# One decoder-block kernel for eight cores: the stages run into each other, and the attention's first work moves under the projection's end

## The chip, the cores and the metric
The kernel runs on the 8 cores of one Trainium2 chip (four cores on each of its two dies) as one program per core. The metric is the device time of one execution in microseconds (us), that of the slowest core. Each core has TensorE (PE in the rows, its weight loads as PEld), VectorE (DVE), ScalarE (ACT), GpSimd (POOL) and SyncE (SP), which here issues nearly all transfers; each works its own instructions in order, and they wait for each other through semaphores.

## What is computed
A decoder block over 512 tokens and 2,048 channels in float32, all of it conditioned on a vector c:

```python
mod = silu(c) @ w_ada + b_ada                      # 2048 x 12288: shift, scale, gate, twice
h = rms_norm(x, norm1_g) * (1 + scale1) + shift1
proj = h @ w_in                                    # Fox q, k, v, forget; NSA q, six k/v, gates
fq, fk, nq, k_slc, k_win = rms-normalised by head  # nq, k_slc, k_win also rotated (rope)
o_fox = softmax(fq k^T * s + c_q - c_k, causal) v  # 8 heads, c = cumsum(log sigmoid(forget))
k_cmp, v_cmp = silu(windows of 32 tokens @ w1) @ w2
o_nsa = g0 * attend(k_cmp, v_cmp) + g1 * attend(selected) + g2 * attend(window)   # 8 heads
x = x + gate1 * (concat(o_fox, o_nsa) @ w_out)
x = x + gate2 * (square(relu(h2 @ w_up)) @ w_down) # h2 from x as h above; w_up 2048 x 8192
```

## The kernel before, in words
Two cores share a tile of 128 query tokens, each with half of the output columns. Every core computes keys and values for all 512 tokens and reads all the weights it needs, in pieces of 128 x 1024 floats (512 KB), 505 of them in one fixed order, STREAM. A weight piece is split in two (ScalarE rounds it to w_hi, VectorE takes the rest as w_lo), three units ahead of TensorE, which multiplies in three products (hi*hi, lo*hi, hi*lo) so that float32 accuracy is kept. A piece of w_ada is multiplied by c and summed on VectorE as it lands, or on TensorE for the last ones.

The program has four stages: `phase_front` (modulation, norm, projection; 89 units), `phase_attention`, `phase_out` (32 units and the second norm), `phase_mlp` (the rest of 128 units of w_up, 64 of w_down). Each opens a block with `nc.Block()`; between two blocks all five engines finish and meet before any goes on. There are three such meetings.

Attention is a loop over 24 items (8 Fox heads, then 8 NSA heads twice, selected and window). TensorE makes the scores of item i, turns the probabilities of item i-2 and multiplies those of item i-3 by the values. In between stand TASKS (transposes of queries and keys, the small compression products) at items given by AT, 16 compression units (`hidden_unit`, each with one piece of w1) given by UNITS_AT, and column sums of w_ada by ADA_AT. Ahead of that:

- VectorE makes `fox_aux`, eight decay rows, one for each Fox head (line 1472), and the first half of the key `windows` (line 1122), which compression unit 0 reads. The two halves of the value windows follow in items 1 and 2.
- GpSimd makes the second half of the key windows, then rotates NSA queries (two calls of `rope`) and keys (four), for which it needs the table `tabs`. Turned queries are wanted at items 3 and 4 (tasks 4 and 5), the first turned keys at item 5 (task 6, which waits for the fourth rotation).
- SP issues w2, tabs and see_tabs, then the pieces. `ring()` chooses the place for each piece: it takes of all places the one that comes free first by a table of items (FREE_FROM and `spent_at`), ties going to the lower number. SP works in order: `load_pieces` waits, ahead of each issue, until what stood in that place was used. Places 0 to 5 (`w_raw`) are in use from the start; the five `early_place`s are the memory of w_hi and w_lo and of one activation chunk, free after the last projection unit.

The last units of the projection stand in ORDER as (8, 3), (6, 5), (8, 4), (6, 6), (8, 5), (6, 7), (8, 6), (8, 7): block 6 goes to the product banks and is evacuated by VectorE after unit 7, block 8 (the second four NSA heads' queries) to a misc bank, from where ScalarE copies it, squares it, and VectorE normalises it.

## Time and profile before
| | us |
|---|---|
| median of 2 runs | 934.53 (907.23 and 961.83) |
| profiled execution | 906.32 |
| its span, slowest core (core 7) | 904.5 |
| spans of the 8 cores | 894.7 to 904.5 |

| engine | busy us | share |
|---|---|---|
| TensorE | 838.0 | 93% |
| VectorE | 740.5 | 82% |
| ScalarE | 478.1 | 53% |
| GpSimd | 65.6 | 7% |
| 16 DMA engines, 272.97 MB | | 91% |

The span says how long the core had work; the time of the execution is a little longer. A busy share is an average over stages: TensorE at 93% says that it is nearly always at work, and that what time the kernel could save stands where it is not. So one looks for the stretches in which TensorE is idle, and reads in the timeline what each of them waited for; the meetings show up as waits for "PEq" with the line of the block that was left.

### The profile page before, as it was taken

The page shows a single profiled execution, that of the slowest core. Times are in us where ns is not written, and L with a number is a line of the kernel's source. Part 1 is how long each engine was busy: PE and PEld are TensorE (multiplying, and loading weights), DVE is VectorE, ACT ScalarE, POOL GpSimd, SP SyncE. Part 2 cuts the span into 40 slices and gives each one's busy share as a digit, 9 for nine tenths or more (in the row PEclk, how much of TensorE's full clock was granted, in tenths as well). Part 3 has the DMA queues.
Part 4 walks back from the last instruction along what each step waited for, and adds up shares of the span by engine and source line. Part 5 has one row for each costly group of instructions (what it writes and reads, how often), then busy time and mean ns, then how long its engine had stood idle before and what let it go on. Part 6 is the DMA issues. An engine that isn't in the chain of part 4 may idle for free. (4 is left out here: it accounts for less than half of the span.)

```text
span 904.5 us, 10954 instructions; the slowest of 8 cores (894.7 to 904.5 us)
## 1 busy us (share of the span) xinstructions
PE 838.0 (93%) x3938; PEld 645.7 (71%) x3938; DVE 740.5 (82%) x1055; ACT 478.1 (53%) x715; POOL 65.6 (7%) x59
## 2 busy tenths in 40 slices
PE   5887899889999999999799979989999999999997
PEld 3665687678878788878565657666777777777775
DVE  5987899888877777897757876888888889888887
ACT  6233333144525234443335446676777777777774
POOL 0000000000000000000390000100110111110000
PEclk9799999989999999999999999999999999999999
DMA  8979999899598999998699999998999989999990
GB/s 265 340 234 334 315 330 325 286 329 308 210 304 283 305 317 299 322 299 296 224 306 332 331 330 329 334 331 298 320 346 296 338 260 326 319 296 344 321 358 31
DMA packets 75318, 272.97 MB, mean 302 GB/s; under 512 B 8406, under 2 KB 9177, under 8 KB 74752
## 3 DMA queue, kind: packets, MB, share of 16 engines
q1 hardware_dynamic: 75168, 272.15, 90.9%
q8 instruction: 31, 0.51, 0.2%
q14 instruction: 23, 0.19, 0.1%
q0 software_dynamic: 96, 0.12, 0.0%
HBM read 271.59 MB, written 0.52 MB: 301 GB/s over the span
## 5 line engine op out<-in xcount | busy, mean ns | idle before, releaser
L395 ACT ACTIVATE w_hi<-w_raw 128x1024 fp32r<-128x1024 f32 x141 | 149.3, 1060 | 188.9 <-PE product_bank L486 96.5
L401 DVE TENSOR_TENSOR w_lo<-w_raw,w_hi 128x1024 fp32r<-128x1024 f32 x141 | 175.7, 1253 | 74.1 <-ACT w_hi L395 71.9
L401 DVE TENSOR_TENSOR w_lo<-keys_values,w_hi 128x1024 fp32r<-128x1024 f32 x125 | 156.2, 1259 | 25.3 <-ACT w_hi L395 22.1
L484 PE MATMUL product_bank<-w_hi,act_hi 128*128 128x512 f32 x384 | 153.3, 399 | 21.7 <-DVE w_lo L401 11.5
L411 DVE CUSTOM_DVE_ANT_0 w_raw<-w_raw,c_spread 128x1024 f32<-128x1024 f32 x136 | 162.4, 1218 | 1.5 <-DMA w_raw<-in_ada 1.5
L395 ACT ACTIVATE w_hi<-keys_values 128x1024 fp32r<-128x1024 f32 x125 | 132.3, 1061 | 40.9 <-PE product_bank L486 40.9
L486 PE MATMUL product_bank<-w_hi,act_lo 128*128 128x512 f32 x384 | 151.3, 394 | 0.0
L485 PE MATMUL product_bank<-w_lo,act_hi 128*128 128x512 f32 x384 | 151.1, 394 | 0.0
L484 PE MATMUL product_bank<-w_hi,o_hi 128*128 128x512 f32 x320 | 134.3, 420 | 8.1 <-DVE w_lo L401 2.8
L486 PE MATMUL product_bank<-w_hi,o_lo 128*128 128x512 f32 x320 | 125.6, 392 | 0.0
L485 PE MATMUL product_bank<-w_lo,o_hi 128*128 128x512 f32 x320 | 125.3, 392 | 0.0
L484 PEld LDWEIGHTS product_bank<-w_hi,act_hi 128*128 128x128 f32 x384 | 73.1, 190 | 41.9 <-DVE w_lo L401 16.5
L484 PEld LDWEIGHTS product_bank<-w_hi,o_hi 128*128 128x128 f32 x320 | 60.0, 187 | 43.6 <-DVE w_lo L401 27.4
L486 PEld LDWEIGHTS product_bank<-w_hi,act_lo 128*128 128x128 f32 x384 | 73.1, 190 | 15.7
L485 PEld LDWEIGHTS product_bank<-w_lo,act_hi 128*128 128x128 f32 x384 | 73.4, 191 | 14.8
L486 PEld LDWEIGHTS product_bank<-w_hi,o_lo 128*128 128x128 f32 x320 | 60.1, 188 | 13.7
L485 PEld LDWEIGHTS product_bank<-w_lo,o_hi 128*128 128x128 f32 x320 | 60.3, 188 | 10.6 <-issue 1.2
L401 DVE TENSOR_TENSOR w_lo<-late_place,w_hi 128x1024 fp32r<-128x1024 f32 x43 | 56.2, 1324 | 10.5 <-ACT w_hi L395 9.8
L395 ACT ACTIVATE w_hi<-late_place 128x1024 fp32r<-128x1024 f32 x43 | 45.5, 1060 | 13.7 <-PE product_bank L486 12.8
L484 PE MATMUL product_bank<-w_hi,u_parts 128*128 128x512 f32 x128 | 51.1, 400 | 0.1
L486 PE MATMUL product_bank<-w_hi,u_parts 128*128 128x512 f32 x128 | 50.3, 393 | 0.0
L485 PE MATMUL product_bank<-w_lo,u_parts 128*128 128x512 f32 x128 | 50.2, 392 | 0.0
(262 smaller groups left out, 1077.7 us busy)
## 6 DMA issues: line engine op xcount, KB each, us to landing
w_raw<-in_weights SPq DMA_DIRECT2D x141, 512.0 KB, 6.9
w_raw<-in_ada SPq DMA_DIRECT2D x140, 512.0 KB, 7.0
keys_values<-in_weights SPq DMA_DIRECT2D x125, 512.0 KB, 7.8
late_place<-in_weights SPq DMA_DIRECT2D x43, 512.0 KB, 8.7
w_raw<-in_cmp SPq DMA_DIRECT2D x11, 512.0 KB, 5.1
front_work<-in_ada SPq DMA_DIRECT2D x9, 512.0 KB, 9.0
keys_values<-in_ada SPq DMA_DIRECT2D x9, 512.0 KB, 11.0
early_place<-in_ada SPq DMA_DIRECT2D x7, 512.0 KB, 7.8
```

The costliest lines, as they stand in the source:

```text
L395: nc.scalar.activation(s.w_hi[:, n % HL], s.slots[SLOT[i]], ACT.Copy).then_inc(s.w_hi_ready, 1)
L401: nc.vector.tensor_tensor(s.w_lo[:, n % HL], s.slots[SLOT[i]], s.w_hi[:, n % HL].bitcast(F32), ALU.subtract).then_inc(s.w_lo_ready, 1)
L411: nc.vector.tensor_tensor_reduce(s.slots[SLOT[i]], s.slots[SLOT[i]], s.c_bc[:, (a % 2) * PIECE:(a % 2 + 1) * PIECE], 1.0, 0.0, ALU.mult, A ...
L484: nc.tensor.matmul(out, a_hi, b_hi, start=start, stop=False)
L485: nc.tensor.matmul(out, a_hi, b_lo, start=False, stop=False)
L486: return nc.tensor.matmul(out, a_lo, b_hi, start=False, stop=stop)
```

## The change
All four stages become lists of functions, one for each engine, and one single block runs them one after the other: the three meetings are gone, and with them `keep_warm` (5 small matmuls ahead of the first). Where a stage overwrites what another engine may still read, single waits on semaphores stand in their place. Beside that:

- Transposes of the Fox queries (tasks 0 and 1) move behind projection units (8, 4) and (8, 5), into misc banks; ScalarE reads them ahead of the last query block.
- The decay rows and the first key windows move on VectorE ahead of the normalisation of the last query block. The value windows move from VectorE's items 1 and 2 to GpSimd, which now makes six window halves in a row, then `fold`.
- The compression units move: unit 0 to item 0, units 1 to 3 to item 1 ahead of tasks 2 and 3 (the NSA queries), 4 and 5 to item 2.
- Pieces: the early places get guards of their own (`EARLY_FROM`, a projection unit each), tabs and see_tabs are issued after three pieces, w2 after ten; the table of free places is new, and `ring()` goes by it.
- In the output stage TensorE may start the units when the first heads' o_lo is there, and the gates are spread at units 7 to 10 rather than 1, 3, 5 and 7.

```diff
-UNITS_AT = {1: (0, 1, 2), 2: (3, 4, 5), 3: (6, 7), 4: (8, 9, 10), 5: (11, 12, 13), 6: (14, 15)}
+UNITS_AT = {0: (0,), 1: (1, 2, 3), 2: (4, 5), 3: (6, 7), 4: (8, 9, 10), 5: (11, 12, 13), 6: (14, 15)}
...
-FREE_FROM = {4: KCV_SLOTS, 5: Q_SLOTS, 8: (*FK_SLOTS, LATE[6], *(LATE[c] for c in (8, 9, 10, 11))), 11: (LATE[15], *FV_SLOTS),
-             13: (LATE[14],), 22: (LATE[12], LATE[13]), 14: (LATE[7],), 16: KRAW_SLOTS}
+FREE_FROM = {2: KCV_SLOTS, 5: Q_SLOTS, 8: (*FK_SLOTS, *(LATE[c] for c in range(6, 11))), 11: (LATE[15], *FV_SLOTS),
+             13: (LATE[14],), 22: (LATE[12], LATE[13]), 14: (LATE[11],), 16: KRAW_SLOTS}
+
+
+TURNS_AT = {UNIT[B_Q + 1, 4]: 0, UNIT[B_Q + 1, 5]: 1}
+LAST_USE = [max(n for n, (_, v) in enumerate(ORDER) if v == u) + 1 for u in range(8)]
+EARLY_FROM = (LAST_USE[1], UNIT_OUT - 2, UNIT_OUT - 2, UNIT_OUT - 1, UNIT_OUT)
...
+            s.keep_fox_queries(act, 0)
+            s.keep_fox_queries(act, 1)
...
+                if n in TURNS_AT:
+                    s.turn_queries(pe, TURNS_AT[n])
...
-            keep_warm(nc, s, s.mb[1], 5)
...
+            dve.wait_ge(s.late_set, FRONT_HALVES)
+            dve.wait_ge(scaled, 4)
+            s.fox_keys_rows()
             mean_square(B_Q + 1)
             inverse(B_Q + 1)
             normalise(B_Q + 1, 0, 4)
-            dve.wait_ge(s.late_set, FRONT_HALVES)
-            dve.wait_ge(scaled, 4)
...
-        fqT, nqT = sb(chunk(6), "fqT", [P, 8, P]), sb(chunk(7), "nqT", [P, 8, P])
-        wins = sb(chunk(8), "windows", [P, 2, WCOLS])
-        s.part = sb(TAIL_AT + 2432, "ada_parts_late", [P, 4 * KT])
+        fqT, nqT = sb(chunk(6), "fqT", [P, 8, P]), sb(chunk(11), "nqT", [P, 8, P])
+        wins = sb(chunk(7), "windows", [P, 2, WCOLS])
...
-            return s.gb[2 + t] if t < 2 else s.mb[1 if t == 3 else 2]
+            return s.mb[(2, 1, 2, 3)[t] if t < 4 else 2]
...
-            sp.dma_start(w2[:, :, :, :], A.w2).then_inc(w2_in, 16)
-            sp.dma_start(tabs, A.tabs[:, B_COS:B_SEE]).then_inc(tabs_in, 16)
-            sp.dma_start(seen[:, :], A.tabs[:, B_SEE:B_END]).then_inc(see_in, 16)
-            guards = {k: ((keys_second, 2), (values_set, 4)) for k in KCV_SLOTS}
+        def sync(sp):
+            guards = {k: ((keys_first, 2), (keys_second, 2), (values_set, 4)) for k in KCV_SLOTS}
             guards |= {k: ((s_done, FOX),) for k in FK_SLOTS}
             guards |= {k: ((turned, TASK["keys", 3] + 1),) for k in KRAW_SLOTS}
             guards |= {k: ((turned, TASK["rotated", 1] + 1),) for k in Q_SLOTS}
             guards |= {k: ((pv_done, FOX),) for k in FV_SLOTS}
-            guards |= {LATE[c]: ((s.cmp_used, 16),) for c in range(8, 12)}
-            guards |= {LATE[6]: ((s_done, FOX),), LATE[7]: ((turned, CS + 1),), LATE[14]: ((turned, TASK["cmp_keys", 0] + 1),),
+            guards |= {LATE[c]: ((s.cmp_used, 16),) for c in range(7, 11)}
+            guards |= {LATE[6]: ((s_done, FOX),), LATE[11]: ((turned, CS + 1),), LATE[14]: ((turned, TASK["cmp_keys", 0] + 1),),
                        LATE[15]: ((s_done, FOX), (turned, TASK["layer2", 1] + 1))}
             guards |= {LATE[c]: ((s.late_set, 6), (s.cmp_used, 16), (s.columns_used, 8)) for c in (12, 13)}
-            load_pieces(sp, A, s, PROJECT_LIMIT, ATTENTION_LIMIT, guards)
+            guards |= {k: ((s.unit_used, EARLY_FROM[i]),) for i, k in enumerate(EARLY_SLOTS)}
+            after_queries = PROJECT_LIMIT + 10
+            load_pieces(sp, A, s, PROJECT_LIMIT, PROJECT_LIMIT + 3, guards)
+            sp.wait_ge(s.unit_used, UNIT_OUT - 1)
+            sp.dma_start(tabs, A.tabs[:, B_COS:B_SEE]).then_inc(tabs_in, 16)
+            sp.dma_start(seen[:, :], A.tabs[:, B_SEE:B_END]).then_inc(see_in, 16)
+            load_pieces(sp, A, s, PROJECT_LIMIT + 3, after_queries, guards)
+            sp.wait_ge(s.normed, NORMED[B_Q + 1])
+            sp.dma_start(w2[:, :, :, :], A.w2).then_inc(w2_in, 16)
+            load_pieces(sp, A, s, after_queries, ATTENTION_LIMIT, guards)
...
+            pool.wait_ge(s.unit_used, LAST_USE[4])
             windows(nc.gpsimd, 0, 1, keys_second)
+            pool.wait_ge(s.unit_used, LAST_USE[5])
+            windows(nc.gpsimd, 1, 0, values_set)
+            pool.wait_ge(s.unit_used, LAST_USE[6])
+            windows(nc.gpsimd, 1, 1, values_set)
+            nc.gpsimd.tensor_tensor(fold[:, :], s.ident[:, 0:64], s.ident[:, 64:P], ALU.add).then_inc(fold_set, 1)
+            pool.wait_ge(s.normed, NORMED[B_Q + 1])
+            nc.gpsimd.memset(pcw[:, NSA * 64:], 0.0).then_inc(fold_set, 1)
...
+        def turn_task(pe, t):
+            bank = bank_of(t)
+            if t < 4:
+                pe.wait_ge(s.normed, NORMED[(FQ_FIRST, FQ_FIRST + 1, B_Q, B_Q + 1)[t]])
+            if t == 2:
+                pe.wait_ge(turned_read, 1)
+            for h in range(4):
+                c = (FOX * HD if t < 2 else 0) + (4 * (t % 2) + h) * HD
+                mm = nc.tensor.transpose(bank[:, h * P:(h + 1) * P], s.qraw[:, c:c + HD], s.ident)
+            mm.then_inc(turned, 1)
+
+        def keep_fox_queries(act, t):
+            act.wait_ge(turned, t + 1)
+            act.wait_ge(s.unit_used, LAST_USE[2])
+            nc.scalar.activation(fqT[:, 4 * t:4 * t + 4, :].rearrange("p h t -> p (h t)"), bank_of(t)[:, :], ACT.Copy,
+                                 scale=s.fq_gain[:, :]).then_inc(turned_read, 1)
+
+        s.turn_queries, s.keep_fox_queries = turn_task, keep_fox_queries
...
-                    await_task(pe, 3)
+                    pe.wait_ge(s.gates_ready, 1)
+                    pe.wait_ge(turned_read, 2)
...
+                else:
+                    pe.wait_ge(s.bank_free[i], B_Q)
...
-            task(0)
-            task(1)
             for i in range(ITEMS + 3):
                 if i < ITEMS:
                     scores(i)
+                if i == 1:
+                    for u in UNITS_AT[i]:
+                        hidden_unit(u)
                 for t in AT.get(i, ()):
                     task(t)
...
+        def fox_keys_rows():
+
+            for h in range(FOX):
+                nc.vector.tensor_scalar(aux[:, h, :], s.decay[:, 0:P], s.base[0:ND, C_M1 + h:C_M1 + h + 1],
+                                        s.base[0:ND, C_M2 + h:C_M2 + h + 1], ALU.mult, ALU.add).then_inc(aux_ready, 1)
+
+            nc.vector.wait_ge(s.unit_used, LAST_USE[3])
+            nc.vector.wait_ge(s.cyclic, 4)
+            windows(nc.vector, 0, 0, keys_first)
+
+        s.fox_keys_rows = fox_keys_rows
+
+        def vector(dve):
             def silu(kv):
...
-                if i in (1, 2):
-                    windows(nc.vector, 1, i - 1, values_set)
...
-        GATE_AT = {1: 0, 3: 1, 5: 2, 7: 3}
-        DIAG_AT = {1: 2, 3: 3}
+        GATE_AT = {7: 0, 8: 1, 9: 2, 10: 3}
+        DIAG_AT = {8: 2, 9: 3}
...
+            sp.wait_ge(s.pv_done, ITEMS)
...
+            pe.wait_ge(s.max_ready, ITEMS)
             for nb in range(NB):
+                if nb == 2:
+                    pe.wait_ge(s.pt_ready, ITEMS)
                 for u in range(8):
+                    if nb == 0 and u % 2 == 0:
+                        pe.wait_ge(s.o_lo_ready, u // 2 + 1)
...
+            dve.wait_ge(s.pt_done, ITEMS)
             gate_diag(0)
             gate_diag(1)
 
+            dve.wait_ge(s.turned_read, s.tasks_read)
...
+        sync, tensor, scalar, vector, gpsimd = zip(front_parts, attention_parts, out_parts, mlp_parts)
+        block = ctx.enter_context(nc.Block())
+
+        @block.sync
+        def _(sp):
+            for stage in sync:
+                stage(sp)
+
+        @block.tensor
+        def _(pe):
+            for stage in tensor:
+                stage(pe)
```

How it moves instructions, at three places. First SP, from the compression pieces on; `w_raw` are the places 0 to 5, `cmp_unit_used` counts compression units that TensorE has done. Before:

```order
L382 DMA w_raw<-in_cmp 128x1024 [waits ada_used] x2
L382 DMA w_raw<-in_cmp 128x1024 [waits w_lo_ready] x3
L580 UNCONDITIONAL_BRANCH
L1098 UNCONDITIONAL_BRANCH [waits barrier_Pool_Activation_PE_DVE_SP_release]
L1100 DMA w_4136<-in_w 128x512
L1101 DMA tabs<-in_tabs 128x1024
L1102 DMA see_tabs<-in_tabs 128x256
L382 DMA early_place_4131<-in_cmp 128x1024
```

Now:

```order
L387 DMA w_raw<-in_cmp 128x1024 [waits ada_used] x2
L387 DMA w_raw<-in_cmp 128x1024 [waits w_lo_ready] x3
L387 DMA w_raw<-in_cmp 128x1024 [waits cmp_unit_used]
L387 DMA early_place_79<-in_cmp 128x1024 [waits unit_used]
L387 DMA early_place_80<-in_cmp 128x1024 [waits unit_used]
L1131 DMA tabs<-in_tabs 128x1024 [waits unit_used]
L1132 DMA see_tabs<-in_tabs 128x256
L387 DMA early_place_81<-in_cmp 128x1024 [waits unit_used]
```

The meeting is gone, and the seventh compression piece, which stood in an early place, now goes to a w_raw place that compression unit 0 has to free; the early places and the tables stand behind it.

Next VectorE, from the last evacuations of the projection to the first scores of the attention (`windows` are the first key windows). Before:

```order
L873 TENSOR_TENSOR keys_values<-product_bank,keys_values 128x512 [waits bank_done] x3
L873 TENSOR_TENSOR keys_values<-product_bank,keys_values 128x512 [waits unit_used]
L878 TENSOR_SCALAR front_work<-front_work 128x4 [waits proj_squared]
L882 RECIPROCAL front_work<-front_work 128x4 [waits proj_rms]
L899 SCALAR_TENSOR_TENSOR keys_values<-keys_values,front_work,gain_bc 128x128 [waits proj_rstd]
L899 SCALAR_TENSOR_TENSOR keys_values<-keys_values,front_work,gain_bc 128x128 x3
L580 UNCONDITIONAL_BRANCH [waits gain_scaled,late_set]
L1389 UNCONDITIONAL_BRANCH [waits barrier_Pool_Activation_PE_DVE_SP_release]
L1472 TENSOR_SCALAR fox_aux<-decay,base_consts 120x128 x8
L1122 TENSOR_TENSOR windows<-keys_values,cols 128x16x32 x2
L1406 ISA probs,neg_max<-product_bank,mask_bf 128x512 [waits scores_done]
```

Now:

```order
L890 TENSOR_TENSOR keys_values<-product_bank,keys_values 128x512 [waits bank_done] x3
L890 TENSOR_TENSOR keys_values<-product_bank,keys_values 128x512 [waits unit_used]
L1440 TENSOR_SCALAR fox_aux<-decay,base_consts 120x128 [waits gain_scaled,late_set]
L1440 TENSOR_SCALAR fox_aux<-decay,base_consts 120x128 x7
L1146 TENSOR_TENSOR windows<-keys_values,cols 128x16x32 [waits cmp_cyclic,unit_used]
L1146 TENSOR_TENSOR windows<-keys_values,cols 128x16x32
L895 TENSOR_SCALAR front_work<-front_work 128x4 [waits proj_squared]
L899 RECIPROCAL front_work<-front_work 128x4 [waits proj_rms]
L916 SCALAR_TENSOR_TENSOR keys_values<-keys_values,front_work,gain_bc 128x128 [waits proj_rstd]
L916 SCALAR_TENSOR_TENSOR keys_values<-keys_values,front_work,gain_bc 128x128 x3
```

The decay rows and the windows come first, the normalisation after them.

Last TensorE at the same place (`windows` marks a compression unit). Before:

```order
L486 MATMUL misc_bank<-w_hi,act_lo 128x512
L470 MATMUL misc_bank<-base_consts 128x128 x5
L580 UNCONDITIONAL_BRANCH
L1165 UNCONDITIONAL_BRANCH [waits barrier_Pool_Activation_PE_DVE_SP_release]
L1244 MATMUL product_bank<-base_consts,keys_values 128x128 x8
L1190 MATMUL product_bank<-auxR,fox_aux 128x512 [waits fox_aux_ready]
L1197 MATMUL product_bank<-keys_values,fqT 128x512 [waits turned_read]
L1244 MATMUL misc_bank<-base_consts,keys_values 128x128 x8
L1190 MATMUL product_bank<-auxR,fox_aux 128x512 [waits fox_aux_ready]
L1197 MATMUL product_bank<-keys_values,fqT 128x512 [waits turned_read]
L1179 MATMUL misc_bank<-w_raw,windows 64x256 [waits landed4,key_windows_first,turned_read]
```

Now:

```order
L490 MATMUL misc_bank<-w_hi,act_lo 128x512
L1240 MATMUL product_bank<-auxR,fox_aux 128x512 [waits fox_aux_ready,bank_free0]
L1247 MATMUL product_bank<-keys_values,fqT 128x512 [waits turned_read]
L1227 MATMUL misc_bank<-w_raw,windows 64x256 [waits key_windows_first,landed4,turned_read,gates_ready]
L1227 MATMUL misc_bank<-w_raw,windows 64x256 x3
L1240 MATMUL product_bank<-auxR,fox_aux 128x512 [waits fox_aux_ready,bank_free1]
L1247 MATMUL product_bank<-keys_values,fqT 128x512 [waits turned_read]
```

The transposes of queries are gone from here (those of the Fox queries stand behind units (8, 4) and (8, 5), those of the NSA queries follow unit 3), and unit 0 stands between the scores of items 0 and 1.

## Rows read from the trace of the kernel before

**Rows 1.** the page: its first line
```profile
span 904.5 us, 10954 instructions; the slowest of 8 cores (894.7 to 904.5 us)
```

**Rows 2.** busy time by stretch (PE, PEld, DVE, ACT, POOL), granted clock, DMA share, GB/s
```profile
441.00:535.00 94.00, 86.83 (x575) 56.00 (x574) 72.06 (x172) 43.34 (x96) 28.86 (x28) 0.98 0.97 321
535.00:625.00 90.00, 79.74 (x348) 59.04 (x348) 71.39 (x96) 60.16 (x82) 6.53 (x3) 0.98 0.99 332
625.00:905.00 280.00, 271.33 (x1169) 206.45 (x1168) 241.64 (x203) 207.82 (x215) 27.23 (x16) 1.00 0.88 294
```

**Rows 3.** timeline of TensorE at the first meeting: start, us, engine, line, operation, idle before
```profile
436.62 1.28 PE L470 MATMUL misc_bank<-base_consts 128*128 128x128 f32 x10
440.88 1.33 PE L1244 MATMUL product_bank<-base_consts,keys_values 128*128 128x128 f32 x8 [2.98 <-PEq L580]
...
449.36 2.81 PE L1179 MATMUL misc_bank<-w_raw,windows 128*64 128x256 f32 x24 [2.70 <-ACT nqT L1347]
...
457.55 0.60 PE L1244 MATMUL misc_bank<-base_consts,keys_values 128*128 128x128 f32 x4
```

**Rows 4.** timeline of TensorE: the first turned keys of item 5
```profile
468.06 0.60 PE L1278 MATMUL misc_bank<-base_consts,keys_values 128*128 128x128 f32 x4
```

**Rows 5.** timeline of VectorE: the two key windows
```profile
444.95 1.93 DVE L1122 TENSOR_TENSOR windows<-keys_values,cols 128x512 f32<-128x512 f32 x2
```

**Rows 6.** decay rows on VectorE (line 1472 alone), by stretch: busy, instructions touching it, clock
```profile
441.30:442.60 1.30, 1.30 (x3) 0.59 0.60 115
...
443.90:445.05 1.15, 1.13 (x6) 0.55 0.97 338
```

**Rows 7.** tile windows: duration in ns, shortest, median, longest
```profile
L1122 DVE TENSOR_TENSOR windows<-keys_values,cols x6: 993/1984/2021, 444.9 to 456.9; 128x512 f32<-128x512 f32 x6
L1122 POOL TENSOR_TENSOR windows<-keys_values,cols x2: 1301/1304/1306, 441.3 to 442.6; 128x512 f32<-128x512 f32 x2
```

**Rows 8.** timeline of GpSimd: last cyclic copy, windows, rotations
```profile
434.85 0.20 POOL L653 COPY keys_values<-keys_values 128x16 f32<-128x16 f32 x1 [1.16 <-DVE keys_values L873]
...
441.30 2.56 POOL L1122 TENSOR_TENSOR windows<-keys_values,cols 128x512 f32<-128x512 f32 x2
446.76 1.27 POOL L1136 TENSOR_TENSOR rope<-keys_values,tabs 128x512 f32<-128x512 f32 x1 [2.90 <-DMA tabs<-in_tabs]
...
461.62 1.27 POOL L1136 TENSOR_TENSOR rope<-keys_values,tabs 128x512 f32<-128x512 f32 x1
...
465.76 1.28 POOL L1136 TENSOR_TENSOR rope<-keys_values,tabs 128x512 f32<-128x512 f32 x1
```

**Rows 9.** timeline of the DMA queue: issues around the first meeting
```profile
422.90 8.49 SPq L382 DMA_DIRECT2D w_raw<-in_cmp  x6
440.83 0.33 SPq L1100 DMA_DIRECT2D w<-in_w  x1
...
442.15 3.48 SPq L382 DMA_DIRECT2D early_place<-in_cmp  x5
```

**Rows 10.** DMA issues from 440.5 to 447.5: KB each, median us to landing
```profile
early_place<-in_cmp SPq DMA_DIRECT2D x5, 512.0 KB, 8.1
tabs<-in_tabs SPq DMA_DIRECT2D x1, 512.0 KB, 5.5
```

**Rows 11.** late column pieces: issue, median us to landing (480:495), first use
```profile
486.24 2.96 SPq L382 DMA_DIRECT2D late_place<-in_ada  x5
...
late_place<-in_ada SPq DMA_DIRECT2D x5, 512.0 KB, 16.8
...
509.20 1.06 PE L457 MATMUL misc_bank<-late_place,c_col 128*32 128x512 f32 x8
```

**Rows 12.** timeline of TensorE at the second meeting
```profile
546.80 1.90 PE L1222 MATMUL misc_bank<-probsT,keys_values 128*128 128x128 f32 x15
550.37 0.47 PE L484 MATMUL product_bank<-w_hi,o_hi 128*128 128x512 f32 x1 [1.68 <-PEq L1020]
```

**Rows 13.** timeline of TensorE at the third meeting
```profile
626.45 0.47 PE L484 MATMUL product_bank<-w_hi,o_hi 128*128 128x512 f32 x1 [1.36 <-PEq L1532]
```

More of the change, by code:

```diff
@@ L464, in keep_columns @@
     nc.scalar.activation(s.ada_rows, s.mb[3][:, :], ACT.Copy).then_inc(s.columns_kept, 1)
-def keep_warm(nc, s, bank, count):
-    for _ in range(count):
-        nc.tensor.matmul(bank[:, 0:P], s.ident, s.ident, start=True, stop=True)
 FILL = (28, 6, 8, 8)
@@ L570, with normed_counts @@
 SQUARES_BEFORE = {b: sum(c for i, c in NORM.values() if i < NORM[b][0]) for b in NORM}
+def normed_counts():
+    counts, total = {}, 0
+    for n in range(SECOND + 1, UNIT_OUT + 1):
+        for back, second in ((4, False), (5, True)):
+            b = ended(n, back) if n < UNIT_OUT else B_Q + 1
+            if b not in NORM or second and b >= B_Q:
+                continue
+            total += {True: 2, False: NORM[b][1] if b >= B_Q else NORM[b][1] // 2}[b < 2]
+            counts[b] = total
+    return counts
 def ended(n, back):
@@ L576, in ended @@
     return b if b != "z" else None
+NORMED = normed_counts()
 def phase_front(nc, A, s, sb):
@@ L1325, in read @@
                 scale = 1.0
-                if kind == "fq":
-                    out, scale = four(fqT), s.fq_gain[:, :]
-                elif kind == "nq":
+                if kind == "nq":
                     out = four(nqT)
@@ L1468, in low @@
                                         ALU.subtract).then_inc(o_lo, 1)
-            for h in range(FOX):
-                nc.vector.tensor_scalar(aux[:, h, :], s.decay[:, 0:P], s.base[0:ND, C_M1 + h:C_M1 + h + 1],
-                                        s.base[0:ND, C_M2 + h:C_M2 + h + 1], ALU.mult, ALU.add).then_inc(aux_ready, 1)
-            windows(nc.vector, 0, 0, keys_first)
             for i in range(ITEMS + 4):
```

126 lines of the change are left out of this document (61 added, 65 removed).

## The prediction, made before the changed kernel was run

> **What bounds the kernel now.** I read the page first: a span of 904.5 us on the slowest core [rows 1]. The busy time by stretch comes next [rows 2]: from 625 to the end TensorE is busy 271.33 of 280 us while the transfers take 0.88 of their time, so TensorE sets the end there, and whatever it starts earlier it ends earlier. From 441 to 625 it is busy 87 of 94 and 80 of 90 us, and the transfers run at 0.97 and 0.99. That they are full need not mean that anyone waits for them: the last column pieces are issued from 486.24 on, the third of five lands 16.8 us after its issue, about 504, and TensorE uses such pieces from 509.20 on [rows 11]. So transfers lead by some 5 us where they are closest.
>
> The timelines then show what the meetings cost. At the first, TensorE ends the projection at 436.62, fills in 1.28 us of `keep_warm`, is idle until 440.88, and comes to compression unit 0 only at 449.36 [rows 3]. At the second it ends at 548.70 and begins the output units at 550.37 [rows 12]. At the third it is idle for 1.36 us [rows 13]. What follows the first meeting hangs on a chain outside TensorE: the tables are issued after it and land at 446.76, where GpSimd starts its six rotations [rows 8]; TensorE wants the first two at 457.55 and after [rows 3], and the fourth for the keys of item 5, which it turns at 468.06 [rows 4].
>
> **The change, part by part.** All starts and ends are on the clock of this trace.
>
> *Third meeting.* Nothing replaces it that is late: unit UP+8 is split by then. TensorE gains its 1.36 us less the usual hand-over: **-1.3**.
>
> *Second meeting.* TensorE goes from the last values straight to the output units; their first three pieces are split during items 19 to 21, and only unit 6, 8 us later, needs the last o_lo. The idle 1.67 us goes [rows 12]: **-1.6**. ScalarE's copy and VectorE's remainder, which filled that time, still run beside it; the three split units, of six matmuls at 0.23 us each (271.33 us over 1169 [rows 2]) and so 1.4 us, cover them. The gates' four broadcasts only move: 0.
>
> *Projection's end.* The eight transposes took 1.33 us after the meeting [rows 3] and now stand between projection units, where TensorE has no gap. So its last unit ends at 436.62 + 1.3 = 437.9, and VectorE's last evacuation, which ended where GpSimd's last copy starts (434.8), at 436.1 [rows 8]. `keep_warm` filled a wait: 0.
>
> *First meeting.* Here I follow the new order. SP has six compression pieces issued by 431.4 [rows 9], as before. The next now goes to a place that compression unit 0 must free, and five early places and both tables stand behind it in SP's order. So the transfers wait for TensorE's unit 0, and that for VectorE's key windows:
>
> - GpSimd makes six window halves of 1.304 us [rows 7] in a row from 436.4: until 444.2.
> - VectorE's eight decay rows run beside them. Before, two such halves ran from 441.30 to 443.86 [rows 8], and in the first 1.30 us of that VectorE, wholly busy, had one ending, one whole and one beginning decay row; once GpSimd was through, six were touched in 1.15 us [rows 6]. So beside GpSimd one takes 1.3 us, alone 0.3. That makes 0.3 + 6 x 1.3 + 0.3: the rows end at 444.5, held for the length of GpSimd's work.
> - The two key windows follow, 1.93 us alone [rows 5]: 446.4.
> - Unit 0: three took 2.81 us at the full clock [rows 3], so 0.94. TensorE has then been idle since about 439.4, with one pair of scores behind it. Before, the granted clock was 0.59, 0.50 and 0.55 of full, the lower of its two levels (1.2 GHz) for most of it, from 441.30 to 445.05 [rows 2, 6], after the idle time from 437.9 to 440.88. I take the lower level: 1.9 us, end at 448.3 (at the full clock 0.9 less).
> - SP starts at 448.4, 7.6 us later than its 440.83 [rows 9]. Three pieces of 0.52 MB are ahead of the table, 2.10 MB with it. Before, the third early piece, issued at about 443.1, landed 8.1 us later [rows 9, 10], 10.4 us after the first issue and 2.49 MB in; 0.39 MB less at 321 GB/s [rows 2] makes 9.2. Tables in at 457.6, against 446.76.
> - Rotations: 4.14 us from one to the next where VectorE had no windows [rows 8]; four end at 457.6 + 16.5 = 474.1. VectorE no longer has windows in items 1 and 2, whose ops took 1.98 us [rows 7], so none is disturbed. TensorE's own path from task 4 (after one rotation) to the keys of item 5 is 10.5 us [rows 3, 4] and comes sooner than three more rotations (12.4).
>
> So the keys of item 5 turn at 474.1 and not at 468.06: **+6.0**. From there on the items are as before, and nothing gives it back. The transfers start 7.6 us later while their users come 6.0 us later; of the lead of 5 us [rows 11] 1.6 goes, and no wait appears. The cover is thin: were it gone, each further us of delay would be one of time.
>
> Sum: +6.0 - 1.6 - 1.3 = +3.1. The profiled execution took 906.3 us; 906.3 + 3.1 = **909.4 us**. That execution stands 0.9 under the lower of the two runs shown (907.23) and 28.2 under their median (934.53); the forecast is for executions like it.
>
> Unknown costs: a decay row beside six window halves, where the trace shows two, lies between 0.3 us (alone) and 1.3 us [rows 6]; I take 1.3, what it did beside the same instruction. A window half on GpSimd lies between 1.30 and the 1.98 that VectorE's took beside a working GpSimd [rows 7]; I take 1.30, which it did take with decay rows beside it. The waits that replace the meetings lie between nothing and the 1.4 to 1.7 us of a meeting; I take 0.1, since each was met earlier.
>
> **Rivals.**
>
> *B, VectorE is not held.* It starts at 436.1, 0.3 us ahead of GpSimd. If it keeps going, eight rows end at 438.5, the windows at 440.4 (alone) to 442.5 (1.98 each), unit 0 at 441.4 to 444.4, the table is in at 450.6 to 453.6, the keys at 467.1 to 470.2: -0.9 to +2.1, in all 902.5 to 905.5, **904**. For it: VectorE is first. Against it: at 440.88 it was first as well, and the third row was held. The Trainium skill, SBUF — State Buffer, section "Who interferes with whom", says that the port pair of the two engines goes to whichever starts first for one whole instruction while the other fully blocks. By that rule, one row for each half of GpSimd's is what back-to-back work on both gives, and the trace agrees (1.30 us for a row of 0.3).
>
> *C, the queue is not what holds.* If the pieces get out as early as now, the rotations are through in time, and TensorE gains its idle time at the first meeting, 3.0 us ahead of 440.88 and 2.7 ahead of 449.36 [rows 3]: 906.3 - 5.7 - 2.9 = **897.7**. For it: it is what the guards on projection units would allow. Against it: the wait for unit 0 stands ahead of them all in SP's order.
>
> *D, slower: both engines hold each other.* If each window half takes 1.98 us, six end at 448.3, the rows at 448.6, the windows at 450.5, unit 0 at 452.4, the table is in at 461.7, the keys turn at 478.2: +10.1 - 2.9, **913.5**. It decides from the point at which a half takes over 1.30. For it: VectorE's halves did so beside rotations. Against: GpSimd's two did not beside decay rows.
>
> **How the numbers follow.** My forecast 0.57, B 0.21, C 0.07, D 0.12, and 0.03 for something outside all of them. The predicted time is 909.4. The range goes from C's edge to D's with some tenths for the clock: 898 to 915; C, what lies beyond D and the part of D that comes out above its estimate stay out, under 2 in 10. A difference of 2% (18 us) is about what a measurement of this kernel can tell from no change, and none of the cases reaches it: faster by over 2% 0.03, within 0.92, slower 0.05.
>
> **What would show it.** Right: no SP issue between about 431 and 448 and then the seventh compression piece; decay rows of 1.3 us while GpSimd makes windows; unit 0 at 446 to 447, about 7 us after the first scores; first rotation at 457 to 458; keys of item 5 turned at 474; then the output units without a gap after the last values, and none at the start of the MLP. Wrong: rotations before 454 (B), SP issues before 440 (C), window halves near 2 us on GpSimd (D), or waits of VectorE or TensorE for pieces of w_ada in items 6 to 20, which would mean that the lead of the transfers did not last.

## The result, and the profile after

The changed kernel took 912.54 us (median of 11 executions, 909.25 to 916.56), the kernel before 906.92 in the same comparison. The ratio is 1.0067, with a 95% interval of 1.0046 to 1.0088: some 6 us slower, and within 2% no change. The forecast was 909.4 in a range of 898 to 915. The direction and the range hold; the increase was forecast at 3.1 us and is about 6.

The profiled execution took 911.3 us. The first line of its page answers to [rows 1]:

```profile
span 909.5 us, 10911 instructions; the slowest of 8 cores (898.0 to 909.5 us)
```

Busy time by stretch on core 5, the slowest, where [rows 2] is core 7 of before (columns: us, then the busy time and count of each engine, the granted clock, the DMA share and GB/s). The first row runs from the projection's last matmul to the keys of item 5:

```profile
434.50:473.50 39.00, 26.89 (x151) 15.99 (x150) 16.44 (x35) 11.44 (x29) 22.53 (x24) 0.78 0.66 204
473.50:551.00 77.50, 70.33 (x449) 46.92 (x449) 59.08 (x157) 36.91 (x83) 8.23 (x8) 0.96 0.99 326
551.00:627.00 76.00, 70.22 (x308) 51.92 (x308) 61.16 (x71) 54.64 (x73) 6.52 (x3) 1.00 1.00 332
627.00:909.50 282.50, 275.16 (x1181) 208.45 (x1179) 244.50 (x206) 209.21 (x218) 27.50 (x16) 1.00 0.90 297
```

The loss is in the first row: TensorE is busy 26.89 of 39.0 us at a granted clock of 0.78, and the transfers fall to 204 GB/s. Behind it they are full again.

VectorE and GpSimd in the timeline, with the decay rows, the six window halves and the key windows (start, duration, engine, line, out<-in, count, and in brackets the idle time before and who ended it):

```profile
432.58 8.06 DVE L1440 TENSOR_SCALAR fox_aux<-decay,base_consts 120x128 bf16<-120x128 bf16 x8
440.57 2.02 DVE L1146 TENSOR_TENSOR windows<-keys_values,cols 128x512 f32<-128x512 f32 x2
433.03 7.57 POOL L1146 TENSOR_TENSOR windows<-keys_values,cols 128x512 f32<-128x512 f32 x6
456.61 1.27 POOL L1157 TENSOR_TENSOR rope<-keys_values,tabs 128x512 f32<-128x512 f32 x1 [12.10 <-DMA tabs<-in_tabs]
```

Eight rows take 8.06 us and end with GpSimd's six halves (7.57 us, 1.26 each), as forecast. TensorE's timeline, to be read beside [rows 3, 4]:

```profile
434.72 1.02 PE L1247 MATMUL product_bank<-keys_values,fqT 128*128 128x512 f32 x2
442.85 1.98 PE L1227 MATMUL misc_bank<-w_raw,windows 128*64 128x256 f32 x8 [7.10 <-DVE windows L1146]
447.00 3.35 PE L1227 MATMUL misc_bank<-w_raw,windows 128*64 128x256 f32 x24
450.29 1.09 PE L1202 MATMUL misc_bank<-base_consts,keys_values 128*128 128x128 f32 x8
460.96 1.09 PE L1295 MATMUL misc_bank<-base_consts,keys_values 128*128 128x128 f32 x4 [5.01 <-POOL keys_values L1164]
473.56 0.63 PE L1329 MATMUL misc_bank<-base_consts,keys_values 128*128 128x128 f32 x4
```

Compression unit 0 waits 7.10 us for VectorE's windows and takes 1.98 us, at the lower of TensorE's two levels. SP's timeline and its issues (last number: median us from issue to landing), beside [rows 9, 10]:

```profile
419.82 25.36 SPq L387 DMA_DIRECT2D w_raw<-in_cmp  x7
445.23 2.02 SPq L387 DMA_DIRECT2D early_place<-in_cmp  x2
447.29 0.63 SPq L1131 DMA_DIRECT2D tabs<-in_tabs  x1
...
tabs<-in_tabs SPq DMA_DIRECT2D x1, 512.0 KB, 9.3
```

The seventh compression piece (the last of the seven in the first line) goes out at 444.85, when unit 0 is done; the table lands at 456.6, 11.8 us later. The prediction had 9.2.

The cores end their projections at different times, so events are compared from each core's last projection matmul. The table gives medians over the eight cores. In all but the kernel before, the eight transposes lie ahead of that matmul. The last 72 projection matmuls show what they cost there, 16.49 us before (core 7) and 17.44 in the changed kernel (core 5), and the same on all cores:

```profile
420.29:436.78 16.49, 16.49 (x75) 13.67 (x74) 11.91 (x19) 4.25 (x4) 0.78 (x4) 1.00 0.80 282
417.21:434.65 17.44, 17.44 (x82) 14.27 (x81) 13.99 (x23) 5.40 (x6) 2.43 (x6) 1.00 0.84 264
```

So 1.0 is to be added where an end is compared with before.

| us after the projection | first rotation | keys of item 5 | keys of item 7 | output units | end |
|---|---|---|---|---|---|
| before | 10.0 | 31.3 | 41.8 | 115.6 | 469.4 |
| changed | 20.8 (17.7 to 23.3) | 37.7 | 48.2 | 119.6 | 474.4 |
| e1 again, tables first | 17.1 | 34.2 | 46.3 | 117.1 | 471.6 |
| e2 again, rows alone | 14.0 | 31.6 | 42.0 | 112.7 | 467.4 |
| e3 again, both | 9.6 | 26.7 | 37.2 | 108.2 | 463.7 |
| e5, meetings back | 20.5 | 37.5 | 48.0 | 120.3 | 476.3 |
| e7, tables behind unit 0 | 17.1 | 34.2 | 46.3 | 117.2 | 471.9 |
| e9, gates back | 20.5 | 38.2 | 48.7 | 119.6 | 473.2 |
| e10, all edits | 9.6 | 26.7 | 37.2 | 107.6 | 461.5 |

Changed against before: 474.4 - 469.4 + 1.0 = +6.0 us for the median core, close to what the times show. By stretch: +7.6 to the keys of item 5 on the profiled core (38.9 for 31.3), +1.0 for the transposes, 0 to item 7 (10.5 us in both), and -2.2 from there to the end (425.4 for 427.6, medians of the cores' own differences).

Ratios, here and below, are of undisturbed executions alone, so they can differ from the quotient of two medians, and where no ratio is given there were none or too few of these.

### The profile page after: what moved, and what is told of

It is laid out like the page before. It is cut to its first block, busy times and chain, and to the rows that moved or that the text cites. A ratio compares the mean times of both kernels' runs of the same rounds, so it can differ in the third digit from the quotient of the medians.

```text
span 909.5 us, 10911 instructions; the slowest of 8 cores (898.0 to 909.5 us)
## 1 busy us (share of the span) xinstructions
PE 839.8 (92%) x3928; PEld 644.7 (71%) x3928; DVE 737.6 (81%) x1051; ACT 478.0 (53%) x715; POOL 69.2 (8%) x63
## 4 chain that ended last, share of the span: by engine, by line
PE 55%; DVE 24%; DMA 8%; ACT 7%; issue 4%; POOL 1%; SPq 0%; ACTq 0%; DVEq 0%; POOLq 0%
PE product_bank L488 15%; PE product_bank L490 14%; PE product_bank L489 14%; DVE w_lo L406 8%; DVE w_raw L421 7%; ACT w_hi L400 5%; DMA w_raw<-in_ada 3%; DMA w_raw<-in_weights 3%; DMA front_work<-in_x 2%; PE misc_bank L1272 2%; PE misc_bank L488 1%; PE misc_bank L490 1%; PE misc_bank L489 1%; PE product_bank L1247 1%; PE misc_bank L1227 1%
## 5 line engine op out<-in xcount | busy, mean ns | idle before, releaser
L406 DVE TENSOR_TENSOR w_lo<-keys_values,w_hi 128x1024 fp32r<-128x1024 f32 x123 | 153.9, 1260 | 24.6 <-ACT w_hi L400 21.4
L488 PE MATMUL product_bank<-w_hi,act_hi 128*128 128x512 f32 x384 | 152.8, 398 | 19.8 <-DVE w_lo L406 10.5
L400 ACT ACTIVATE w_hi<-keys_values 128x1024 fp32r<-128x1024 f32 x123 | 130.2, 1060 | 42.4 <-PE product_bank L490 42.4
L488 PEld LDWEIGHTS product_bank<-w_hi,act_hi 128*128 128x128 f32 x384 | 72.8, 190 | 40.2 <-DVE w_lo L406 16.3
L489 PEld LDWEIGHTS product_bank<-w_lo,o_hi 128*128 128x128 f32 x320 | 60.3, 188 | 10.7 <-issue 1.4
L406 DVE TENSOR_TENSOR w_lo<-late_place,w_hi 128x1024 fp32r<-128x1024 f32 x44 | 58.3, 1342 | 9.4 <-ACT w_hi L400 8.4
L400 ACT ACTIVATE w_hi<-late_place 128x1024 fp32r<-128x1024 f32 x44 | 46.3, 1060 | 13.2 <-PE product_bank L490 13.0
```

Source lines behind the costliest of these rows:

```text
L400: nc.scalar.activation(s.w_hi[:, n % HL], s.slots[SLOT[i]], ACT.Copy).then_inc(s.w_hi_ready, 1)
L406: nc.vector.tensor_tensor(s.w_lo[:, n % HL], s.slots[SLOT[i]], s.w_hi[:, n % HL].bitcast(F32), ALU.subtract).then_inc(s.w_lo_ready, 1)
L488: nc.tensor.matmul(out, a_hi, b_hi, start=start, stop=False)
L489: nc.tensor.matmul(out, a_hi, b_lo, start=False, stop=False)
```

## The experiments

Each edit is made on the changed kernel. The first runs of e1 to e4 have no interval; the kernel before took 949.38 us on their chip, where the profiled executions had granted clocks of 0.87 to 0.94. Their times stand beside that, and only the events of their traces are used.

**Tables first (e1).** SP issues both tables ahead of the seventh compression piece.

```diff
-            load_pieces(sp, A, s, PROJECT_LIMIT, PROJECT_LIMIT + 3, guards)
             sp.wait_ge(s.unit_used, UNIT_OUT - 1)
             sp.dma_start(tabs, ...)
             sp.dma_start(seen[:, :], ...)
-            load_pieces(sp, A, s, PROJECT_LIMIT + 3, after_queries, guards)
+            load_pieces(sp, A, s, PROJECT_LIMIT, after_queries, guards)
```

> The changed kernel took 912.5 us, the one before 906.9. Theory A (the tables come late because SP's queue stands behind compression unit 0): here SP issues both tables ahead of the seventh compression piece, once projection unit 87 is done, so at about 433 us in place of 447.3. They should land by 440, and GpSimd's first rotation then waits only for the NSA queries' transposes, read at about 451.5: 5 us sooner than its 456.6. Keys of item 5 turned 5 us sooner; time 907.5 us (906.5 to 909). Everything else, the wait of compression unit 0 for the key windows (7.1 us) included, stays. Rival R (the tables are not what the items wait for; TensorE's late and slow unit 0 and what follows it on TensorE set the pace): rotations start sooner but the keys of item 5 turn as late as now; time 912.5 us.

Measured: 950.29 us against 949.38. Again on another chip:

> The run with the tables first again, since the first one had a lower TensorE clock throughout and its time stands alone. From its trace: keys of item 5 turned 33 to 34 us after the projection's last matmul (the changed kernel 35 to 40, median 37.7; the kernel before 31.3), output units at 114 to 117 (119.6; 115.6). On the cores whose tables came latest that is 3.5 to 5 us: 912.5 - 4 = 908.5 us, level with the kernel before within 0.3%. Rival R (tables do not set the pace): 0.6% slower than the kernel before, as the changed kernel.

Measured: ratio 1.0034 (0.999 to 1.0077). Core 0 of the second run, SP's timeline, the table's issue and GpSimd's first rotation:

```profile
428.20 0.33 SPq L1130 DMA_DIRECT2D tabs<-in_tabs  x1
439.74 0.33 SPq L387 DMA_DIRECT2D w_raw<-in_cmp  x1
tabs<-in_tabs SPq DMA_DIRECT2D x1, 512.0 KB, 3.5
446.77 1.27 POOL L1156 TENSOR_TENSOR rope<-keys_values,tabs 128x512 f32<-128x512 f32 x1 [7.38 <-PE misc_bank L1201]
```

The rotation now waits for TensorE's transposes of the NSA queries and no longer for the table, and the keys of item 5 come 3.5 us sooner. At those of item 7 only 1.9 is left, at the end 2.8 (medians). The rest is a matter of the clock: from the keys of item 5 to those of item 7, core 0 needs 12.10 us and core 4 of the same execution 10.51 for the same matmuls (the clock is the third column from the end).

```profile
463.80:475.90 12.10, 12.09 (x78) 8.64 (x79) 3.25 (x8) 3.20 (x8) 7.81 (x8) 0.86 0.90 273
466.06:476.57 10.51, 10.51 (x79) 7.28 (x80) 4.32 (x8) 3.20 (x8) 7.80 (x8) 1.00 1.02 366
```

Neither is idle. Core 0 did part of the stretch at the lower level, as seven of the eight cores did, after 34 us in which TensorE was busy for 25. What decides it is not shown: in the changed kernel TensorE was busy 26.9 of the 39 us before, at 0.78, and then took 10.5 us for these matmuls. Rival R is out: the tables do set the pace, for 3.5 us of it.

**Rows alone (e2).** GpSimd's windows wait for VectorE's decay rows.

```diff
+            pool.wait_ge(aux_ready, FOX)
             pool.wait_ge(s.unit_used, LAST_USE[4])
             windows(nc.gpsimd, 0, 1, keys_second)
```

> GpSimd waits for VectorE's eight decay rows before it begins its six window halves. Theory A: the rows, alone, take 0.3 us each and are through 2.4 us after they begin (8.1 in the changed kernel, held by GpSimd). VectorE's two key windows then run beside GpSimd, about 2 us each, and end at about 439 in place of 442.6; compression unit 0, SP's seventh piece and the tables all come 3.8 us sooner, and so do the keys of item 5: 912.5 - 3.8 = 908.7 us (907.5 to 910). Rival H (the rows are slow for a reason of their own, such as late inputs): they take 8 us again, and the time rises by GpSimd's later windows to 913 or more.

Measured: 947.17 us against 949.38, and again:

> The run with the decay rows alone again. From its trace: compression unit 0 begins 1.9 us after the projection's last matmul (8.2 in the changed kernel) and runs at the higher clock (1.1 us, not 2.0), the first rotation comes at 13.4 (20.8), the output units at 111.3 (119.6). Theory A: 912.5 - 8 = 904.5 us, 0.3% faster than the kernel before (0.1 to 0.5). Rival R2 (what is won before the items is lost to transfers behind them): no faster than 908 us.

Measured: ratio 0.9997 (0.9966 to 1.0027). Core 5 of the second run, VectorE, GpSimd and TensorE:

```profile
438.57 1.86 DVE L1441 TENSOR_SCALAR fox_aux<-decay,base_consts 120x128 bf16<-120x128 bf16 x8
440.35 1.95 DVE L1146 TENSOR_TENSOR windows<-keys_values,cols 128x512 f32<-128x512 f32 x2
440.57 9.36 POOL L1146 TENSOR_TENSOR windows<-keys_values,cols 128x512 f32<-128x512 f32 x6 [1.64 <-issue]
442.58 1.08 PE L1228 MATMUL misc_bank<-w_raw,windows 128*64 128x256 f32 x8 [0.85 <-DVE windows L1146]
```

The same eight rows take 1.86 us, so the 8.06 were GpSimd's doing. The first expectation had the key windows at 2 us each; they take 1.95 together, and unit 0 begins 6.3 us sooner and not 3.8. It also runs in 1.08 us: with a short wait before it TensorE keeps its higher level. The end comes 7.0 us sooner (474.4 to 467.4), where 8 were expected: the table still lands 11.0 us (median) after SP's first issue, and the first rotation waits for it.

**Both (e3).** The two edits together.

> Both edits: tables first in SP's queue, and GpSimd's windows behind VectorE's decay rows. Theory A: the tables land by 440; the NSA queries are turned when compression units 0 to 3 are through, 3.8 us sooner than in the changed kernel, so the first rotation comes at about 447.8, 8.8 us sooner than 456.6, if GpSimd's own windows (through by 446) let it. The keys of item 5 come up to 8.8 us sooner: 912.5 - 8.8 = 903.7 us. TensorE is busy 26.9 of the 39 us between the projection and these keys, so up to 2 us of that may be lost to its own path: 903.5 to 906. Rival R (tables do not matter): 908.7 us, as with the rows alone.

Measured: 943.68 us against 949.38, and again:

> The run with both edits again (tables first, GpSimd's windows behind the decay rows). In its first traces the first rotation came 9.6 us after the projection's last matmul and the output units 107 us after it, against 120 in the changed kernel and 114 to 116 in the kernel before; the decay rows took 1.9 us. Theory A: 912.5 - 13 = 899.5 us, 0.8% faster than the kernel before (0.6 to 1.0). Rival R (the gain is lost again further on, because transfers set the end of the items): no faster than the kernel before by more than 0.2%.

Measured: 904.42 us, ratio 0.992 (0.9871 to 0.9968): faster than both kernels. In the second run the first rotation begins at 9.6 on every core, now set by GpSimd's own windows (9.36 us, the first of them beside VectorE's), and the keys of item 5 are turned 17.1 us later. The edits gain 2.8 and 7.0 us alone and 10.7 together. Less arrives than the 13 us expected: two of the cores also lose 2.7 and 4.5 us in the output's units 12 to 17, where GpSimd waits for a late transfer of `x_other`.

**Early places first (e4).** Where two landing places are free at the same item, an early place is taken.

```diff
-key=lambda k: (free[k], k))
+key=lambda k: (free[k], k not in EARLY_SLOTS, k))
```

> The order in which landing places are taken prefers, where two are free at the same item, the five early places to the place that compression unit 0 frees. The seventh to eleventh compression piece and the tables then wait only for projection units, and SP is issuing through the projection's end; the twelfth piece is the first to wait for unit 0. Theory A: tables land by about 441, the first rotation waits for the NSA queries at about 451.5: 912.5 - 5 = 907.5 us, as in the run with the tables alone moved; that five pieces come 10 us sooner is worth nothing, since no one waits for them. Rival C of the prediction (once the queue is free, the idle time at the end of the projection goes as a whole): 906.9 - 9 = 898 us. Rival R: 912.5 us.

Measured: 948.83 us against 949.38, and 950.29 with the tables moved alone. SP's seventh piece goes out 6 us before the projection's end and not 10 us after it, yet the first rotation comes at 16.3 after it and the output units at 114.4, as in e1 there (16.2 and 114.2). This decides against rival C: the queue was what held the tables, but with it free, unit 0 still waits for the windows, and the five pieces that come early are waited for by nobody.

**The changed kernel again (c0).**

> The changed kernel once more, so that the experiments beside it have it on their own chip. Every theory: 0.6% slower than the kernel before, as in the first comparison (912.5 against 906.9 us), and the chain as it was: first rotation 18 to 23 us after the projection's last matmul, output units some 117 to 121 us after it, where the kernel before has 9 to 11 and 114 to 116.

Measured: ratio 1.0061 (0.9994 to 1.0128). First rotation at 18.0 to 22.0, output units at 116.6 to 120.5.

**Meetings back (e5).** The second and third meeting return: three blocks in place of one, for front and attention, output, and MLP.

> The changed kernel with the second and third meeting of all engines put back, nothing else. By the prediction's terms they are worth 1.6 and 1.3 us: TensorE idle 1.3 to 1.7 us at each, 912.5 + 2.9 = 915.4 us. Rival M (the waits that replaced them cost as much): 912.5 us.

Measured: 924.71 us where the changed kernel took 925.50, without a ratio, so the trace decides. TensorE at the two meetings, core 5:

```profile
549.90 0.47 PE L488 MATMUL product_bank<-w_hi,o_hi 128*128 128x512 f32 x1 [1.83 <-PEq L1985]
628.21 0.47 PE L488 MATMUL product_bank<-w_hi,o_hi 128*128 128x512 f32 x1 [1.36 <-PEq L1985]
```

From the keys of item 7 to the end it takes 428.6 us (median of the cores' own differences) against 425.6 in c0, beside which it ran: 3.0 us for both, 2.9 forecast. Rival M is out. Of the 3.0, 1.0 lies in the first 36 matmuls of the output (9.96 us for 8.88), a loss that the kernel before did not have: it takes 10.54 there with the meeting, and e9, below, 10.54 without.

**Tables behind unit 0 (e7).** SP stands as long as in the changed kernel, then issues the tables ahead of the pieces.

```diff
-            load_pieces(sp, A, s, PROJECT_LIMIT, PROJECT_LIMIT + 3, guards)
+            sp.wait_ge(s.cmp_used, 1)
             sp.wait_ge(s.unit_used, UNIT_OUT - 1)
```

(the pieces follow as in e1)

> SP still stands until compression unit 0 is done, but then issues the two tables first and the pieces after them. It measures the term that came out too small: the prediction gave the tables 9.2 us from SP's first issue, of which the three pieces of 0.52 MB ahead of them are a part, and they took 11.8. Theory Q (what they pay for is the bytes ahead of them on queues that other cores load as well): with nothing ahead they land 5 to 6 us after their issue, as the 5.5 before, so about 16 us after the projection's last matmul; the rotations then wait for the NSA queries at 16.5 to 17, as in the run with the tables first, and the time is its own, about 907.5 us. Theory S (transfers start slowly after the queue has stood idle for 12 us, whatever is ahead): landing 8 us or more after the issue, first rotation at 19 or later, time 909.5 us or more.

Measured: ratio 1.0095 (1.0027 to 1.0162), which does not tell it from the changed kernel. SP on core 5, and the table's issue:

```profile
447.50 0.33 SPq L1131 DMA_DIRECT2D tabs<-in_tabs  x1
447.87 0.60 SPq L1132 DMA_DIRECT2D see_tabs<-in_tabs  x1
448.51 0.43 SPq L387 DMA_DIRECT2D w_raw<-in_cmp  x1
...
tabs<-in_tabs SPq DMA_DIRECT2D x1, 512.0 KB, 3.6
```

The table lands 3.6 us after its issue, after the same pause of 16 us in SP's issues. Theory S falls: an idle queue starts at once. What the table pays for in the changed kernel is the three pieces ahead of it. The time was expected at 907.5 us and is not reached: two cores ran the items at a lower clock (output units at 123.8 and 123.6), one lost 2.7 us in the output's units 12 to 17 to a late `x_other`, and five of the six others lose 1.6 us between items 5 and 7, as in e1. In the trace the median core ends 2.0 us sooner than in c0 (473.9 to 471.9).

**Gates back (e9).** The broadcasts of the gates return to output units 1, 3, 5 and 7.

```diff
-        GATE_AT = {7: 0, 8: 1, 9: 2, 10: 3}
-        DIAG_AT = {8: 2, 9: 3}
+        GATE_AT = {1: 0, 3: 1, 5: 2, 7: 3}
+        DIAG_AT = {1: 2, 3: 3}
```

> The changed kernel with the four gate broadcasts back at output units 1, 3, 5 and 7 (the change had put them at 7 to 10). The prediction gave that move nothing. In the changed kernel the first 36 matmuls of the output take 8.9 us and the next 36 take 12.0, before 10.5 and 9.9; with the third 36 that is 31.4 against 30.4. Theory G (at 7 to 10 each broadcast adds its 0.5 us to TensorE's path; at 1 to 7 they lie in waits for VectorE's splits): 30.4 again, 1.0 us faster, 911.5 us, which only the trace can tell. Rival: the 1.0 us comes from the splits being behind after the meeting is gone, and stays.

Measured: ratio 1.0088 (1.0053 to 1.0124), which overlaps the changed kernel's. The first 108 matmuls of the output, in the windows of before (core 7), changed (core 5) and e9 (core 5), in this order:

```profile
550.38:580.84 30.46, 29.44 (x117) 21.48 (x117) 23.23 (x24) 21.56 (x25) 2.13 (x1) 1.00 1.00 329
```
```profile
555.13:586.38 31.25, 29.88 (x120) 21.24 (x118) 24.02 (x25) 22.24 (x26) 2.13 (x1) 1.00 1.00 326
```
```profile
553.22:583.69 30.47, 29.37 (x119) 21.50 (x118) 23.82 (x25) 22.09 (x26) 2.14 (x1) 1.00 1.00 333
```

By thirds of 36: 10.5, 9.9 and 10.0 before, 8.9, 12.0 and 10.4 in the changed kernel, 10.5, 9.9 and 10.0 in e9, alike on all eight cores within 0.1. In all, 31.3 us against 30.5 (medians): the move cost 0.8 us. A broadcast is two matmuls and delays TensorE by 0.9 us wherever it stands, so the four are not what differs. In the changed kernel TensorE waits for a split of VectorE's at unit 3,

```profile
559.79 0.50 PE L488 MATMUL product_bank<-w_hi,o_hi 128*128 128x512 f32 x1 [0.31 <-DVE w_lo L406]
```

and units 2 and 3 take 0.6 us more than two units without a wait (1.36 each). Before and in e9 the broadcasts at units 1 and 3 keep TensorE busy there, and no split is waited for until unit 10. That is most of the 0.8.

**All edits (e10).** e1, e2, e4 and e9 together.

> All edits together on the changed kernel: tables first, GpSimd's windows behind the decay rows, early places first, gate broadcasts back. The run with the first two reached 904.4 us on its chip against 925.4 (median) of the kernel before, 0.8% faster among like runs. Theory: the early places are worth nothing, the gates 1.0 us at most, so 898.5 us, 0.9% faster than the kernel before (0.7 to 1.1). It fails if transfers that start earlier make anyone wait, or if the broadcasts do not fit.

Measured: 903.83 us, ratio 0.9939 (0.9913 to 0.9966). Its median core ends at 461.5, against 463.7 in e3 and 474.4 in the changed kernel. Its items 0 to 7 on core 1, where nothing waits for tables:

```profile
434.10:471.30 37.20, 33.30 (x229) 20.51 (x228) 19.46 (x44) 15.11 (x39) 33.91 (x32) 1.00 0.95 311
```

TensorE runs at its higher level throughout, and the transfers go on at 311 GB/s through what was the gap. Against before the trace gives 461.5 + 1.0 - 469.4 = -6.9 us, 0.8%, inside the interval.

## Why the prediction came out as it did

The chain of waits ran as forecast, link by link, and the loss stands where it was looked for. The term that failed is the landing of the table; the gates and the third meeting were mis-sized too, and the meetings' sum held by luck.

*Third and second meeting, -1.3 and -1.6.* The sum fits the medians: 3.0 by e5, and -2.2 from the keys of item 7 to the end with 0.8 lost at the gates. The parts do not. e9 has the gates where before has them and no meeting, and takes 353.8 us from the first output matmul to the end, the kernel before 353.9: the third meeting was worth 0.1 and not 1.3. TensorE wins 0.5 or 0.9 us around the boundary (from the 193rd to the 290th of the matmuls that read o_hi or o_lo: 32.3 us before, 31.4 or 31.8 in the changed kernel), and 0.3 is given back later in the MLP (101.8 us for 101.5, 501st to 901st). From the keys of item 7 to the output, where the second meeting falls, the medians are 73.8 and 71.0, but part of that is the clock. Cores 7 and 1 of before and cores 2 and 3 of the changed kernel, at like clocks in pairs (first and third, second and fourth):

```profile
478.54:550.37 71.83, 62.53 (x406) 42.39 (x405) 55.91 (x150) 35.71 (x79) 0.00 (x0) 0.98 1.00 332
476.17:550.07 73.90, 65.06 (x406) 44.82 (x405) 55.94 (x150) 35.72 (x79) 0.00 (x0) 0.93 0.99 332
481.35:551.26 69.91, 62.59 (x406) 42.63 (x405) 55.22 (x149) 35.08 (x77) 0.00 (x0) 0.98 0.99 329
477.58:549.56 71.98, 64.80 (x406) 44.73 (x405) 55.25 (x149) 35.08 (x77) 0.00 (x0) 0.93 1.00 331
```

At a like clock the second meeting is worth 1.9, so both together 2.0, and the other 1.0 is a clock that was lower on more cores of before. No run shows whether the change has a part in that.

*The gates, 0.* The second term that failed. "The gates' four broadcasts only move" counted the instructions and not the cover: at the early units they filled a wait of TensorE for splits, which is bare in the changed kernel. e9 gives 0.8 us.

*Transposes, 1.3 under the projection.* 1.0, by the last 72 projection matmuls. The 1.33 of before was read in a stretch with a lower granted clock.

*Decay rows held by GpSimd.* Right: 8.06 us in the changed kernel, 1.86 without GpSimd's windows. The page SBUF — State Buffer of the Trainium skill, section "Who interferes with whom", says that the port pair goes to one of the two engines for a whole instruction, and the trace agrees with it for this pair: six halves of 1.26 us, and the rows end with them. Rival B falls, and rival D too, since the halves stayed at 1.26 us.

*Unit 0 and SP's wait.* Right: unit 0 ends 10.2 us after the projection's last matmul on each core, 10.4 forecast, at the lower clock as taken, and SP starts behind it.

*The table's landing, 9.2 us after SP's first issue.* The step that failed: the tables, taken to be in 19.7 us after the projection, came 22.0 after it on the profiled core. From SP's first issue it was 11.8 there, over the eight cores 7.5 to 13.1 with a median of 10.5. The working took one core's one landing of before and the rate of a stretch that was running already. But in the changed kernel three pieces stand ahead of the table, and it shares what its core gets with them: 9.3 us from its own issue on the profiled core, where it takes 3.6 with nothing ahead (e7). Since the kernel's time is that of its slowest core, it is the late landings that count: the four cores whose first rotation comes at 21.3 or later after the projection are the four that end last after it (474.5 to 475.2, the others 470.6 to 474.2). Why one core's pieces come in at twice the time of another's isn't settled; that the cores share what the memory gives would fit, and no run took it apart.

*Four rotations, 16.5.* 17.0 on the profiled core and in the median, from the first to the keys of item 5 (16.6 to 17.3 over the cores).

For the profiled core that makes: +3.1 forecast, +2.3 for the table, +0.4 for the rotations, +0.8 for the gates, -0.3 for the transposes and about -0.1 for the meetings as the medians have them, +6.2. Against the median core of before its trace shows 474.9 - 469.4 + 1.0 = +6.5. For the median core the table's term is only +1.1 (first rotation at 20.8), the sum 5.0, and the medians of the ends differ by 6.0: 1.0 us stays open there.

*No new wait for column pieces.* Right: items 5 to 7 take 10.5 us as before, and the output units follow the last values without a gap.

## What to carry to other kernels

When a landing place is given to a transfer, ask what frees it and what stands behind that transfer in the queue's order: here one wait on a unit of TensorE's held two tables whose place was free: they go out at 11.5 to 13.0 us after the projection, in e1 at -1.3, and 11.5 us of that are the wait. Count work that is moved by the cover at its new place and at its old one: decay rows of 1.9 us became 8.1 beside GpSimd, and the gate broadcasts, equally long at both places, cost 0.8 more in all, since a wait that they had filled came out. And when an urgent transfer goes out behind others of its size, take its latency as a range over the cores, with the late end for the time.

## What the runs showed of the hardware

- A table of 512 KB lands 3.5 to 4.8 us after its issue where nothing of its queue is ahead of it (the second runs of e1 and e3, and e7), also after 16 us in which the queue issued nothing, and 6.1 to 11.7 us behind three pieces of the same size. In e10, with nothing ahead and five pieces close behind, it was 3.5 to 6.1.
- A meeting of all engines leaves TensorE idle for 1.36 to 1.83 us, and that idle time does not tell what it costs: taking the second away brought 1.9 us, taking the third away 0.1.
- TensorE's granted clock was 0.78 in a stretch in which it was busy for 26.9 of 39 us, and it can be low in one without idle time: the same matmuls of items 5 and 6 took 12.1 us with a mean granted clock of 0.86, and 10.5 at 1.00. So nearly half of the 3.5 us that the tables brought in e1 and e7 was lost again.
- Which of VectorE and GpSimd gives way is not fixed by the operations. Beside GpSimd's windows, VectorE's decay rows waited (8.06 us for 1.86), one row for each half, and GpSimd's did not (1.26 us each). VectorE's windows, the same operation on the same form as GpSimd's, kept about 1.0 us each where they had begun first (440.35 against 440.57 in e2), and GpSimd's first half took 2.85 us:

```profile
L1146 POOL TENSOR_TENSOR windows<-keys_values,cols x6: 1298/1352/2851, 440.6 to 448.6; 128x512 f32<-128x512 f32 x6
L1146 DVE TENSOR_TENSOR windows<-keys_values,cols x2: 1010/1016/1022, 440.4 to 441.3; 128x512 f32<-128x512 f32 x2
```

- In the kernel before, the same windows of VectorE had taken 1.98 each [rows 7] beside GpSimd's rotations, which are of the same operation again and had begun first (449.54 against 449.60, 454.89 against 454.96). So the order of the starts fits both cases; no run changed the order alone.
